# Three low weight halves dealt out anew between VectorE and GpSimd, one sink copy earlier, one tanh ahead of an exponential

## What was changed

It moves work between engines and within their orders, and changes no computation.

- Low halves: 25.1 and 27.1 go from VectorE to GpSimd, 26.1 goes from GpSimd to VectorE. GpSimd gets one half more in all, VectorE one less.
- GpSimd does `sinks.0` right after lo.25.0, ahead of three more low halves; it was behind lo.27.0.
- ScalarE, layer 1: hi.27.0 ahead of hi.26.1, hi.27.1 ahead of the tanh of G1.1, and hi.28.0 behind exp1.1.
- VectorE, layer 1: the new lo.26.1 and G1.1's multiply stand behind rows1.1.
- Layer 0, window 2: the tanh of the gate group G.2.1 ahead of the exponential exp.2.2 on ScalarE, and its multiply ahead of added.2.0 on VectorE.

```diff
--- before.py
+++ after.py
@@ -202,12 +202,12 @@
-probs.2.0 exp.2.2 G.2.1 probs.2.1 V.3.6 exp.2.3 hi.13.0 probs.2.2 G.2.0 V.3.4 hi.13.1 hi.14.1 exp.2.4 probs.2.3 V.3.5
+probs.2.0 G.2.1 exp.2.2 probs.2.1 V.3.6 exp.2.3 hi.13.0 probs.2.2 G.2.0 V.3.4 hi.13.1 hi.14.1 exp.2.4 probs.2.3 V.3.5
...
-G1.0.1 norm1.0 square.0 rms.0 hi.25.1 hi.26.0 KV.0.0 hi.26.1 hi.27.0 rot.3 rot.2 G1.1.1 hi.28.0 hi.27.1 exp1.0 exp1.1
+G1.0.1 norm1.0 square.0 rms.0 hi.25.1 hi.26.0 KV.0.0 hi.27.0 hi.26.1 rot.3 rot.2 hi.27.1 G1.1.1 exp1.0 exp1.1 hi.28.0
...
@@ -227,7 +227,7 @@
-K.2.2 K.2.3 probs.2.0 gated.1.5 rows.2.2 added.2.0 G.2.1 probs.2.1 gated.2.0 added.2.1 rows.2.3 gated.2.1 rows.2.4
+K.2.2 K.2.3 probs.2.0 gated.1.5 rows.2.2 G.2.1 added.2.0 probs.2.1 gated.2.0 added.2.1 rows.2.3 gated.2.1 rows.2.4
...
@@ -235,11 +235,11 @@
-rot.0 rot.1 G1.0.1 norm1.0 Q1.1.1 rms.0 prepare.KV.0.0 KV.0.0 lo.25.1 rot.3 rot.2 rows1.0 G1.1.1 rows1.1 Q1.2.1
-lo.27.1 rows1.2 rows1.3 rot.4 probs1.0 Q1.3.1 added1.0 gated1.0 probs1.1 probs1.2 rows1.4 added1.1 G1.2.1 probs1.3
-gated1.1 rot.5 added1.2 gated1.2 rows1.5 added1.3 gated1.3 rows1.6 probs1.4 y1.0123 G1.3.1 added1.4 rows1.7 probs1.5
-gated1.4 added1.5 gated1.5 probs1.6 O1.0.1.0123 probs1.7 added1.6 gated1.6 y1.45 added1.7 gated1.7 O1.1.1.0123 y1.67
-O1.1.1.45 O1.0.1.45 O1.0.1.67 O1.1.1.67 last
+rot.0 rot.1 G1.0.1 norm1.0 Q1.1.1 rms.0 prepare.KV.0.0 KV.0.0 rot.3 rot.2 rows1.0 rows1.1 lo.26.1 G1.1.1 Q1.2.1
+rows1.2 rows1.3 rot.4 probs1.0 Q1.3.1 added1.0 gated1.0 probs1.1 probs1.2 rows1.4 added1.1 G1.2.1 probs1.3 gated1.1
+rot.5 added1.2 gated1.2 rows1.5 added1.3 gated1.3 rows1.6 probs1.4 y1.0123 G1.3.1 added1.4 rows1.7 probs1.5 gated1.4
+added1.5 gated1.5 probs1.6 O1.0.1.0123 probs1.7 added1.6 gated1.6 y1.45 added1.7 gated1.7 O1.1.1.0123 y1.67 O1.1.1.45
+O1.0.1.45 O1.0.1.67 O1.1.1.67 last
...
@@ -248,8 +248,8 @@
-lo.26.0 lo.26.1 lo.27.0 sinks.0 sinks.3 lo.28.0 sinks.4 lo.28.1 sinks.5 sinks.6 lo.29.0 lo.29.1 lo.30.0 lo.30.1
-sinks.7 lo.31.0 lo.31.1 lo.32.0 lo.32.1 last
+sinks.0 lo.25.1 lo.26.0 lo.27.0 lo.27.1 sinks.3 lo.28.0 sinks.4 lo.28.1 sinks.5 sinks.6 lo.29.0 lo.29.1 lo.30.0
+lo.30.1 sinks.7 lo.31.0 lo.31.1 lo.32.0 lo.32.1 last
...
@@ -360,7 +360,7 @@
-TAIL_LO = "PV PV VV PV PP PV PP PP PP PV PP PV PP PP PP PP PP".split()
+TAIL_LO = "PV PV VV PV PP PV PP PP PP PP PV PP PP PP PP PP PP".split()
```

## The program it belongs to

```python
def layer_ab(x, norm_g, w_in, rel_bias, f_bias, w_out):
    h = rms_norm(x, norm_g)
    proj = h @ w_in
    qa, ka, va, qb, kb, vb, f_logit, gate = split_cols(proj, ...)
    log_f = jax.nn.log_sigmoid((f_logit + f_bias).astype(jnp.float32))
    ya = chunked_relbias_attention(heads(qa, 8), heads(ka, 8), heads(va, 8), rel_bias)
    yb = forgetting_attention(heads(qb, 8), heads(kb, 8), heads(vb, 8), log_f)
    y = jnp.concatenate([ya, yb], axis=-1) * jax.nn.silu(gate)
    return x + y @ w_out

def layer_c(x, norm_g, w_in, sinks, w_out):
    h = rms_norm(x, norm_g)
    q, k, v, gate = split_cols(h @ w_in, ...)
    y = sliding_window_sink_gqa(rope(q), rope(k), v, sinks)
    return x + (y * jax.nn.silu(gate)) @ w_out

def reference(x, ...):
    x = layer_ab(x, ...)
    x = layer_c(x, ...)
    return rms_norm(x, norm_f)
```

## The kernel as it stood

| what | before |
|---|---|
| time, median of 3 runs | 369.65 us (368.52 to 371.71) |
| the profiled execution's own time | 370.31 us |
| its span, slowest core (core 2) | 368.5 us |
| spans of the 8 cores | 363.1 to 368.5 us |
| mean granted TensorE clock, cores 0 to 3 / 4 to 7 (medians) | 0.957 / 0.985 |
| TensorE matmuls busy | 354.7 us (96%) |
| VectorE busy | 246.0 us (67%) |
| ScalarE busy | 228.3 us (62%) |
| GpSimd busy | 159.7 us (43%) |
| a low half of 128x1024 in the tail, median: GpSimd / VectorE | 2.41 us / 1.23 to 1.30 us |
| rounding of one such half on ScalarE, mean | 1.05 us |

### One profiled run, no edit

The page is one execution under the profiler, slowest core; times in us unless marked ns, Lnnn a source line. Parts: engine busy times, 40 slices in busy tenths (PEclk is TensorE's granted clock), DMA queues, the critical chain, the costliest instruction groups (busy, mean ns, idle before and its releaser), DMA issues.

```text
span 368.5 us, 6694 instructions; the slowest of 8 cores (363.1 to 368.5 us)
## 1 busy us (share of the span) xinstructions
PE 354.7 (96%) x2399; PEld 332.1 (90%) x2399; DVE 246.0 (67%) x665; ACT 228.3 (62%) x454; POOL 159.7 (43%) x131
## 2 busy tenths in 40 slices
PE   8799999999999999999999999999999999989992
PEld 6699988899999999999888989999988898989881
DVE  2898767747478456445463954756687898788865
ACT  2469794736476745442454547454877587999952
POOL 0003546510537718160005305652542629887990
PEclk9988899989999999999999999999889999889997
DMA  6999630612633053203140281233758429995301
GB/s 177 333 312 337 241 114 2 173 60 41 217 115 116 0 159 126 62 3 116 64 164 18 98 209 52 30 128 91 251 184 259 148 95 332 273 347 158 126 12 58
DMA packets 19985, 53.41 MB, mean 145 GB/s; under 512 B 5472, under 2 KB 7520, under 8 KB 19952
## 3 DMA queue, kind: packets, MB, share of 16 engines
q1 hardware_dynamic: 19808, 52.96, 45.5%
q10 hardware_dynamic: 144, 0.03, 0.1%
HBM read 51.64 MB, written 0.56 MB: 142 GB/s over the span
## 4 chain that ended last, share of the span: by engine, by line
PE 81%; DVE 6%; ACT 5%; DMA 5%; issue 2%; SPq 1%; DVEq 0%; ACTq 0%
PE J L748 57%; PE PV L1161 6%; PE T L1060 5%; PE S L1139 5%; DMA WVFRAW<-in_w_first 3%; DMA BIAS_B<-cum_forget 2%; PE T L748 2%; PE S L748 2%; ACT WR L643 1%; DVE L L1213 1%; PE PV L1175 1%; PE PV L748 1%; ACT LP L1441 1%; ACT PT L1065 1%; PE PV L1432 0%
## 5 line engine op out<-in xcount | busy, mean ns | idle before, releaser
L648 POOL TENSOR_TENSOR W<-WRAW,W 128x1024 fp32r<-128x1024 f32 x45 | 108.2, 2422 | 136.1 <-ACT W L643 135.7
L748 PE MATMUL J<-W,hT 128*128 128x256 f32 x744 | 99.0, 290 | 0.7 <-DVE SGF L914 0.3
L748 PE MATMUL J<-hT,W 128*128 128x512 f32 (+3 forms) x512 | 98.9, 349 | 0.0
L748 PEld LDWEIGHTS J<-W,hT 128*128 128x128 f32 x744 | 93.7, 197 | 1.4 <-DVE W L648 0.6
L748 PEld LDWEIGHTS J<-hT,W 128*128 128x128 f32 x512 | 85.5, 191 | 7.2
L643 ACT ACTIVATE W<-WRAW 128x1024 fp32r<-128x1024 f32 x48 | 49.2, 1053 | 3.4 <-DMA WRAW<-in_w_in 3.3
L1181 ACT ACTIVATE L<-L,negm 128x640 f32<-128x640 f32 (+2 forms) x24 | 23.3, 970 | 23.0 <-DVE negm L1213 23.0
L1065 ACT ACTIVATE PT<-T 128x512 fp32r<-128x512 f32 (+2 forms) x56 | 24.5, 484 | 18.6 <-PE T L1060 16.2
L1069 DVE TENSOR_TENSOR PT<-T,PT 128x512 fp32r<-128x512 f32 (+2 forms) x56 | 28.6, 547 | 3.7 <-ACT PT L1065 3.5
L648 POOL TENSOR_TENSOR WR<-WRRAW,WR 128x1024 fp32r<-128x1024 f32 x11 | 26.1, 2408 | 8.7 <-ACT WR L643 8.7
L1139 PE MATMUL S<-KX,QX 128*128 128x512 f32 (+2 forms) x96 | 24.3, 360 | 0.2 <-DVE negm L1213 0.2
(11 more groups left out here) (207 smaller groups left out, 592.9 us busy)
## 6 DMA issues: line engine op xcount, KB each, us to landing
WRAW<-in_w_in SPq DMA_DIRECT2D x48, 512.0 KB, 5.8
WRRAW<-in_w_out SPq DMA_DIRECT2D x16, 512.0 KB, 6.7
xt<-in_xt SPq DMA_DIRECT2D x8, 512.0 KB, 12.3
XN<-in_x_rows SPq DMA_DIRECT2D x8, 512.0 KB, 12.0
BIAS_B<-cum_forget SPq DMA_DIRECT2D x8, 512.0 KB, 6.5
HK<-in_ext_bias SPq DMA_DIRECT2D x8, 192.0 KB, 4.3
WVFRAW<-in_w_first SPq DMA_DIRECT2D x4, 264.0 KB, 9.9
X<-in_x_rows SPq DMA_DIRECT2D x2, 512.0 KB, 5.0
```

The costliest lines, as they stand in the source:

```text
L648: eng.tensor_tensor(parts[LO], raw, parts[HI].bitcast(F32), ALU.subtract)\
L748: mm = nc.tensor.matmul(products, lhsT, rhs, start=(m == 0), stop=(m == per - 1))
```

## A guess before measuring

The prediction took TensorE to bound the kernel, with only its short waits to win. It summed 0 to -0.3 us in layer 0 and +0.4 in layer 1 to about +0.1: 369.7 us, between 367.7 and 371.4.

## Timing with the edit

The edit hardly moved the run time (+0.48%).

With the change the kernel took 370.9 us (median of 20 runs), before it 369.56 us (median of 20). The medians lie 1.3 us apart. Two of the 20 runs with the change, at 387.4 and 388.1 us, fell into the chip's slower state, and the ratio, taken without them, is 1.0048, with a 95% interval of 1.0029 to 1.0067: by it the change costs about 1.8 us of 369.56, between 1.1 and 2.5. It is a small loss, but clear of the noise.

The account below looks back on a forecast made before the run.

Parts of the forecast that it names:

- VectorE's new half and G1.1's multiply delay Q1.2's rotation: Layer 1: about 1.25 us plus the multiply ahead of the rotation, rows 0.5 us sooner; rotation ends near 333.4.
- the forecast's 0.4 us: Layer 1: ScalarE begins the transposes that need Q1.2's rotation about 0.4 us later, with the early 0.3 already inside.
- frees Q1.2's second part: Layer 1: GpSimd makes the low half about 2 us sooner, so TensorE starts this part 0.3 us earlier.
- the extra half on GpSimd gates nothing: GpSimd's extra low half, 2.41 us, was expected to cost nothing in the forecast sum.
- load 27's halves come sooner: Layer 1: the low halves of load 27 come sooner, but then gate nothing; no gain counted.
- The way to slower that the prediction named: GpSimd's extra half shifts the output weights' last low halves; tail ends 1.5 us later, at 371.2 us.
- the earlier tanh in layer 0: Layer 0: the 0.33 us wait for the gate's multiply goes, but the bias wait remains; gain 0 to 0.3 us.
- no change that can be told: Whole kernel: the outcome called likeliest; chance of staying within 1% was 0.93.

## Review

### Why the prediction held its range and missed the change

The main cause of the 1.8 us: VectorE's low half of load 26 was put at a moment when GpSimd was in a low half of its own, and the two didn't run at once. VectorE's took 3.06 us in place of 1.22, with the rotation of the query group Q1.2, TensorE's transposes and ScalarE's chain behind it. With GpSimd's half held back until VectorE's was done, and nothing else changed, the half took 1.22 us again and the kernel went from 1.0048 of the kernel before to 0.9986; with VectorE's half moved behind the rotation, to 1.0012. Both were measured on one chip, where the changed kernel with one tiny instruction more had 1.0069. Times of the tail are told below from one mark, VectorE's last value write of KV.0.0.

- **That VectorE's new half and G1.1's multiply delay Q1.2's rotation: right, and the term was mis-sized.** The prediction put in 1.25 us for the half and had the transposes feed ScalarE about 0.4 us late. The half took 3.06 us, the rotation ended 9.5 us after the mark in place of 6.9, and ScalarE started 1.6 us late on core 4. The failed step is the price: taken from a half that ran alone, for one that meets GpSimd. With GpSimd's half held back, the rotation ended at 7.64 us, and ScalarE started 0.2 us sooner than before on core 4, in part because the first score rows came 0.4 us sooner. So the loss at this place is the collision. Even without it, the forecast's 0.4 us was too much, and two things in it don't hold. The prediction adds G1.1's multiply to what stands ahead of the rotation, but by the order of before it stood there already (`rows1.0 G1.1.1 rows1.1 Q1.2.1`). And it overlooked that ScalarE's tanh, now behind a rounding, keeps that multiply waiting: with the half moved behind the rotation VectorE was idle for 0.64 us there. The half partly fills this idle time, so that its place costs the rotation 0.4 us (it ended at 7.64 us with the half ahead and no collision, at 7.24 with the half behind it), not 1.25.
- **The rows of before already told it.** On core 2, in the profile before:

```profile
295.95 2.40 POOL L648 TENSOR_TENSOR W<-WRAW,W 128x1024 fp32r<-128x1024 f32 x1 [4.58 <-ACT W L643]
...
297.05 2.39 DVE L648 TENSOR_TENSOR W<-WRAW,W 128x1024 fp32r<-128x1024 f32 x1
```

  GpSimd's half ends at 298.35, VectorE's 1.09 us later, at 299.44: the same distance as with the change, where GpSimd's half ended at 329.03 and VectorE's at 330.12 on core 4. The half of 1.22 us, at 332.24 on core 2 before, ran while GpSimd did none. The Trainium skill, "SBUF — State Buffer", section "Who interferes with whom", says that a VectorE instruction with two SBUF inputs contends with a GpSimd instruction that reads SBUF; its section "Summary: rules for kernel authors" says that the second one to issue is blocked until the first finishes. This case's traces agree, in both directions: a GpSimd half took 3.35 us beside VectorE's of 1.30 before, and a GpSimd copy that takes 0.19 us alone took 1.19 behind VectorE's half after. They differ in one small thing: the blocked half on VectorE ended 1.09 us after the other, 0.13 sooner than its 1.22 us alone.
- **That a low half of load 25 (lo.25.1), now made by GpSimd, frees Q1.2's second part: right, by 0.3 us forecast, more where the clock was full.** On core 4 that part of TensorE's group started 1.77 us after the mark before, having waited 0.81 us, and 0.71 us after it with the change: 1.06 us sooner. Core 2, on which the forecast rests, shows a mean granted clock of 0.81 there (319 to 329 us) and a wait of only 0.32 us. The first score rows came 0.4 us sooner on core 4. The collision then ate it.
- **That the extra half on GpSimd gates nothing, and that load 27's halves come sooner: right.** The kernel with VectorE's half moved behind the rotation keeps GpSimd's extra half and came to 1.0012. The way to slower that the prediction named, GpSimd ending the output weights late, didn't happen: on core 4 the last four halves start 15.53 us after ScalarE's mark (its first row on Q1.2's transposes), before and after alike. The time that it gave, 371.2 us, was near the measured 370.9 for a cause that it didn't have.
- **That the earlier tanh in layer 0 gives 0 to 0.3 us: right, at the low end.** Alone it measured 1.000 (0.9973 to 1.0027); the wait for the gate's multiply went on all cores and came back behind the bias on some.
- **The sum.** +0.1 us was forecast, about 1.8 us measured. The forecast's own terms, 0 to -0.3 and +0.4, add up to between +0.1 and +0.4; it took the lowest. The tail of core 4, from the mark to the end, grew by 2.13 us, from 43.30 to 45.43. In it the collision is 1.84 us (ScalarE starts at 10.01 us with it, 8.17 with GpSimd held back), all else up to there is -0.21 (8.17 against 8.38), and 0.36 us are at the very end, where a VectorE instruction of the last RMSNorm waits longer since one VectorE instruction fewer stands before it. The remaining 0.1 us comes behind that and is within what the cores of one profile differ by. The prediction has neither the collision nor the 0.36. Its range (367.7 to 371.4 us) held 370.9, and the change stayed within 1%, but that is owed to the width of the range: no change that can be told was called the likeliest outcome, and this one can be told.

TensorE's clock doesn't explain the loss. It was cut on some cores in this stretch in five of the six kernels profiled: on core 4 after, the mean granted clock was 0.50 to 0.53 in each microsecond from 328 to 331 (0.5 is the lower of the two levels, 1.2 GHz), after TensorE had been busy for 0.49 us of the one from 326 to 327. But on cores 0, 2 and 7 it was 1.00, and ScalarE still started 10.03 to 10.05 us after the mark.

### What to carry to other kernels

Price an elementwise instruction with two SBUF inputs on VectorE by what GpSimd does at that moment, not by its length alone: look at both engines' rows for the same stretch, and add what is left of the other's instruction. When such work is dealt out between the two, it is safest where the other engine waits anyway, or behind the work that the critical path wants; here one added wait on GpSimd, which had time to spare, brought the kernel back to the time of before. The usual length of an instruction in the profile can be that of one that ran with no neighbour; the longest of the group (2.39 us beside 1.22) is where to look for the collision.

### What the runs showed of the hardware

- VectorE and GpSimd, each subtracting 128x1024 halves in SBUF, did so one after the other. Beside each other, 1.22 us became 2.39 and 3.04 to 3.10 us on VectorE, and 2.4 became 3.35 to 3.39 on GpSimd; whichever was second ended a little less than its own length after the first (1.09 us against 1.22 on VectorE, 2.2 against 2.4 on GpSimd).
- One VectorE instruction fewer in the stream gave 0.36 us more between two instructions at its end, on all 8 cores; with one instruction put in some 330 us earlier the two starts were 0.21 to 0.22 us apart again. No row shows what VectorE does in the gap. The Trainium skill, "Runtime: NRT & Kernel Launch", section "Instruction fetch mechanics", says that instructions are fetched in blocks, with the cost of a block's boundary mostly hidden; that would fit, and no run here shows a fetch at that moment.
